# Latent attention on one Trainium2 core: two heads per unit with the values as weights, and an earlier row gather in the experts

### What is the reference?

```python
def mla_mixer(c_q, c_kv, k_rope, q_norm_g, w_qb, kv_norm_g, w_kvb, cos, sin):
    B, S = c_q.shape[0], c_q.shape[1]
    q = (rms_norm(c_q, q_norm_g) @ w_qb).reshape(B, S, MLA_HEADS, MLA_NOPE + MLA_ROPE)   # 8 heads, 64 + 32
...
    kv = (rms_norm(c_kv, kv_norm_g) @ w_kvb).reshape(B, S, MLA_HEADS, MLA_NOPE + MLA_V)  # 64 + 64
    k_nope, v = kv[..., :MLA_NOPE], kv[..., MLA_NOPE:]
...
    def one_block(args):                       # 128 queries against all 1024 keys
        qn, qp = args
        s = (jnp.einsum('bqhd,bkhd->bhqk', qn, k_nope, preferred_element_type=jnp.float32)
             + jnp.einsum('bqhr,bkr->bhqk', qp, k_pe, preferred_element_type=jnp.float32)) * scale
        p = jax.nn.softmax(s, axis=-1)
        return jnp.einsum('bhqk,bkhd->bqhd', p.astype(v.dtype), v)
...
        mo = memory_attention(qm.reshape(B, S, MEM_HEADS, HEAD_DIM), mem, mem_w_kv[i]).reshape(B, S, MEM_WIDTH)
        y = jnp.concatenate([mix, mo], axis=-1) @ w_out
        x = layer_norm(ALPHA * x + y, ln_mix_g[i], ln_mix_b[i])
        f = hierarchical_moe(...)              # top 1 of 4 groups, top 2 of its 8 experts: silu(x Wg) * (x Wu) @ Wd
        x = layer_norm(ALPHA * x + f, ln_ffn_g[i], ln_ffn_b[i])
```

### What does the change do?

The unit is now two heads and one tile of queries, 32 units in all. The product with the values has the 64 columns of values of a head as weights and the transposed probabilities as the moving side (128 columns); the two heads write the two halves of the partitions of one bank. The result so stands transposed, as the output projection wants it, and is kept in `mla_t`; of the six transposes for each tile in the output projection of layer 1, two (the memory part) are left. Since the sum of a query now belongs to a column, the reciprocals are spread over 64 columns for each head, transposed by one TensorE transpose, copied out, and multiplied in on the way out of the bank. Four q and four k buffers take the place of two; heads 0 and 1 are both projected ahead of the loop, and one of eight projection steps stands in each unit of the first three head pairs. The stream is written out without a hardware loop. In the experts the gather of expert e+4 is issued ahead of the scatter of expert e, where it was the gather of e+3.

```diff
--- before.py
+++ after.py
+        recip_wide = sb("recip_wide", [P, 2, DH])
+        recip_t = sb("recip_t", [P, P])
...
-        mix = [ring_at(0, TT, 512), ring_at(0, TT, 768)]
+        mix = [ring_at(0, TT, 512), ring_at(16, TT, GW)]
+        mla_t = ring_at(0, 4, S)
...
-        q_head = ring_at(32, 2, S)
-        k_head = ring_at(40, 2, S)
+        q_heads = [ring_at(kb, S) for kb in (32, 36, 56, 60)]
+        k_heads = [ring_at(kb, S) for kb in (40, 44, 88, 92)]
...
                 gather(2, n0 + 1, 0)
+                gather(3, n0 + 1, 1)
                 for b in range(2):
-                    gather(3 + b, n0 + 1 + b, 1 - b)
+                    gather(4 + b, n0 + 2, b)
                     scatter(b, n0, b, first=l == 0)
                 with pool.Fori(0, (NE - 6) // 2) as i:
                     for b in range(2):
-                        gather(2 * i + 5 + b, n0 + i + 2 + b, 1 - b)
+                        gather(2 * i + 6 + b, n0 + i + 3, b)
                         scatter(2 * i + 2 + b, n0 + i + 1, b)
-                gather(NE - 1, n0 + NE // 2 - 1, 1)
...
-                    for c in range(nct):
-                        last = nc.tensor.transpose(ps[:, 4 + c // 4, (c % 4) * P:(c % 4 + 1) * P], mix[l][:, t, c * P:(c + 1) * P], ident[:])
+                    for c in range(4 - 2 * l):
+                        last = nc.tensor.transpose(ps[:, 4, c * P:(c + 1) * P], mix[l][:, t, c * P:(c + 1) * P], ident[:])
...
-                            last = mm(ps[:, 2 * b + h], mix_t[:, b, c], w_out[l][:, c, h * HALF:(h + 1) * HALF], c == 0, c == nct - 1)
+                            lhsT = mla_t[:, c, t * P:(t + 1) * P] if l == 1 and c < 4 else mix_t[:, b, c - 4 * l]
+                            last = mm(ps[:, 2 * b + h], lhsT, w_out[l][:, c, h * HALF:(h + 1) * HALF], c == 0, c == nct - 1)
...
-                for j in range(4):
-                    head_projection(0, 0, j)
-
-                def step(v, ahead, now, behind):
-                    if ahead:
-                        w = plus(v, 1)
-                        n, b, t = latent_idx(w), w[1] % 2, w[1] % TT
-                        h, hb = 2 * w[0] + w[1] // TT, (w[1] // TT) % 2
-                        if t == 0:
-                            pe.wait_ge(head_act, 4 * h + 4)
-                            pe.wait_ge(head_dve, 2 * h + 2)
-                        pe.wait_ge(probs, u0 + n - 1)
-                        for c in range(2):
-                            last = mm(ps[:, 2 * b + c], q_head[0:QKB, hb, t * P:(t + 1) * P], k_head[0:QKB, hb, c * HALF:(c + 1) * HALF])
-                        last.then_inc(scores, 1)
-                    if now:
-                        n, b, t = latent_idx(v), v[1] % 2, v[1] % TT
-                        pe.wait_ge(probs, u0 + n + 1)
-                        pe.wait_ge(pt_act, u0 + n)
-                        pe.wait_ge(pt_dve, u0 + n)
-                        for c in range(TT):
-                            last = nc.tensor.transpose(ps[:, 4 + c // 4, (c % 4) * P:(c % 4 + 1) * P], prob[:, b, c * P:(c + 1) * P], ident[:])
-                        last.then_inc(probs_t, 1)
-                        if projects(v):
-
-                            head_projection(2 * v[0] + v[1] // TT + 1, (v[1] // TT + 1) % 2, t - 2)
-                    if behind:
-                        w = plus(v, -1)
-                        n, b = latent_idx(w), w[1] % 2
-                        h = 2 * w[0] + w[1] // TT
-                        pe.wait_ge(pt_act, u0 + n + 1)
-                        pe.wait_ge(pt_dve, u0 + n + 1)
-                        pe.wait_ge(o_out, u0 + n)
-                        for c in range(TT):
-                            last = mm(ps[:, 6, b * DH:(b + 1) * DH], prob_t[:, b, c * P:(c + 1) * P], v_b[:, c, bass.ds(h * DH, DH)], c == 0, c == TT - 1)
-                        last.then_inc(pv, 1)
-                latent_pipeline(pe, step)
+                for h in range(2):
+                    for j in range(4):
+                        head_projection(h, j)
+
+                def score(u, hd):
+                    m, t = divmod(u, TT)
+                    h = 2 * m + hd
+                    if t == 0:
+                        pe.wait_ge(head_act, 4 * h + 4)
+                        pe.wait_ge(head_dve, 2 * h + 2)
+                    if u > 0:
+                        pe.wait_ge(probs, u0 + 2 * u + hd - 1)
+                    for c in range(2):
+                        last = mm(ps[:, 2 * hd + c], q_heads[h % 4][0:QKB, t * P:(t + 1) * P], k_heads[h % 4][0:QKB, c * HALF:(c + 1) * HALF])
+                    last.then_inc(scores, 1)
+
+                def turn(u, hd):
+                    n = 2 * u + hd
+                    pe.wait_ge(probs, u0 + n + 1)
+                    pe.wait_ge(pt_act, u0 + n)
+                    pe.wait_ge(pt_dve, u0 + n)
+                    for c in range(TT):
+                        last = nc.tensor.transpose(ps[:, 4 + c // 4, (c % 4) * P:(c % 4 + 1) * P], prob[:, hd, c * P:(c + 1) * P], ident[:])
+                    last.then_inc(probs_t, 1)
+
+                def values(u):
+                    m = u // TT
+                    pe.wait_ge(pt_act, u0 + 2 * u + 2)
+                    pe.wait_ge(pt_dve, u0 + 2 * u + 2)
+                    pe.wait_ge(recip_kept, u + 1)
+                    for c in range(TT):
+                        for hd in range(2):
+                            h = 2 * m + hd
+                            last = mm(ps[DH * hd:DH * hd + DH, 6, 0:P], v_b[:, c, h * DH:(h + 1) * DH], prob_t[:, hd, c * P:(c + 1) * P], c == 0, c == TT - 1)
+                    last.then_inc(pv, 2)
+
+                def reciprocals(u):
+                    pe.wait_ge(den_ready, DEN0["mla"] + 2 * u + 2)
+                    pe.wait_ge(o_out, u0 + 2 * u)
+                    nc.tensor.transpose(ps[:, 6, P:2 * P], recip_wide[:].rearrange("p h c -> p (h c)"), ident[:]).then_inc(recip_ps, 1)
+
+                score(0, 0)
+                score(0, 1)
+                turn(0, 0)
+                for u in range(PAIR_UNITS):
+                    more = u + 1 < PAIR_UNITS
+                    if more:
+                        score(u + 1, 0)
+                    turn(u, 1)
+                    reciprocals(u)
+                    m, t = divmod(u, TT)
+                    if m + 1 < MLA_H // 2:
+                        head_projection(2 * m + 2 + t // 4, t % 4)
+                    if more:
+                        score(u + 1, 1)
+                    values(u)
+                    if more:
+                        turn(u + 1, 0)
...
-            def head_copy(h, hb, j):
+            def head_copy(h, j):
 
                 act.wait_ge(head_ps, 4 * h + j + 1)
-                act.wait_ge(scores, unit0[(1, "mla")] - TT + TT * h)
-                dst = (q_head if j < 2 else k_head)[0:DH, hb, (j % 2) * HALF:(j % 2 + 1) * HALF]
+                if h >= 4:
+                    act.wait_ge(scores, unit0[(1, "mla")] + 2 * TT * (h // 2 - 1))
+                dst = (q_heads if j < 2 else k_heads)[h % 4][0:DH, (j % 2) * HALF:(j % 2 + 1) * HALF]
                 half = j - 2 if j > 2 else 0
                 nc.scalar.copy(dst, ps[half * DH:(half + 1) * DH, 7]).then_inc(head_act, 1)
 
             def latent_attention():
                 u0 = unit0[(1, "mla")]
...
+                def exponentials(u, hd):
+                    n = 2 * u + hd
+                    act.wait_ge(max_ready, u0 + n + 1)
+                    if u > 0:
                         act.wait_ge(probs_t, u0 + n - 1)
-                        nc.scalar.activation(prob[:, b], ps[:, 2 * b:2 * b + 2].rearrange("p a b -> p (a b)"), ACT.Exp,
-                                             bias=neg_max[:, b, 0:1], scale=SCALE_B, accum_out=stat[:, b, 1, 0:1]).then_inc(probs, 1)
-                    if now:
-                        n, b = latent_idx(v), v[1] % 2
-                        act.wait_ge(probs_t, u0 + n + 1)
-                        act.wait_ge(pv, u0 + n - 1)
-                        nc.scalar.copy(prob_t[:, b, 0:HALF], ps[:, 4]).then_inc(pt_act, 1)
-                        if projects(v):
-                            head_copy(2 * v[0] + v[1] // TT + 1, (v[1] // TT + 1) % 2, v[1] % TT - 2)
-                latent_pipeline(act, step)
+                        act.wait_ge(den_ready, DEN0["mla"] + 2 * u)
+                    nc.scalar.activation(prob[:, hd], ps[:, 2 * hd:2 * hd + 2].rearrange("p a b -> p (a b)"), ACT.Exp,
+                                         bias=neg_max[:, hd, 0:1], scale=SCALE_B, accum_out=stat[:, hd, 1, 0:1]).then_inc(probs, 1)
+
+                def turned(u, hd):
+                    n = 2 * u + hd
+                    act.wait_ge(probs_t, u0 + n + 1)
+                    act.wait_ge(pv, u0 + 2 * u)
+                    nc.scalar.copy(prob_t[:, hd, 0:HALF], ps[:, 4]).then_inc(pt_act, 1)
+
+                exponentials(0, 0)
+                exponentials(0, 1)
+                turned(0, 0)
+                for u in range(PAIR_UNITS):
```

(160 more changed lines are left out.)

### What did one profiled run look like?

One profiled execution on the slowest core, in us unless ns is written; L12 is line 12 of the kernel. 1 busy time (PEld: TensorE's weight loads), 2 busy tenths in 40 slices (PEclk: granted clock), 3 DMA queues, 4 the chain that ended last, 5 costly groups with the idle time before them and its releaser, 6 DMA issues. The chain is left out here.

```text
span 2507.4 us, 38419 instructions
## 1 busy us (share of the span) xinstructions
PE 2278.8 (91%) x15351; PEld 1232.9 (49%) x15351; DVE 818.9 (33%) x1819; ACT 465.5 (19%) x943; POOL 345.5 (14%) x401
## 2 busy tenths in 40 slices
PE   8999998868999999987889999989689999999874
PEld 4665667454444444433536777765534444444322
DVE  2132325543121212213625565542431212212116
ACT  0030305220010101101333333332200110101001
POOL 0000000331111111131500000003211111111305
PEclk9999998978999999988989999999789999999997
DMA  9031105256999999976210000010469999999735
GB/s 342 1 112 57 39 0 195 87 203 236 391 384 382 389 383 394 378 295 227 83 50 5 5 2 2 1 68 34 194 252 388 391 381 390 380 390 381 281 149 201
DMA packets 98860, 534.31 MB, mean 213 GB/s; under 512 B 23040, under 2 KB 46880, under 8 KB 73824
## 3 DMA queue, kind: packets, MB, share of 16 engines
q1 hardware_dynamic: 80672, 491.28, 50.2%
q0 software_dynamic: 18112, 41.99, 4.7%
HBM read 510.16 MB, written 41.45 MB: 220 GB/s over the span
## 5 line engine op out<-in xcount | busy, mean ns | idle before, releaser
L837 PE MATMUL banks<-ring,arena 128*32 128x256 f32 (+2 forms) x10080 | 1375.3, 465 | 40.7 <-issue 16.5
L837 PEld LDWEIGHTS banks<-ring,arena 128*32 128x32 f32 (+2 forms) x10080 | 551.1, 125 | 800.5 <-issue 664.4
L837 PE MATMUL banks<-ring 128*128 128x256 f32 (+2 forms) x848 | 311.8, 519 | 4.9 <-issue 3.0
L1807 DVE TENSOR_TENSOR arena<-arena,banks 128x384 f32<-128x384 f32 x65 | 36.0, 554 | 654.2 <-ACT arena L1384 654.2
L837 PE MATMUL banks<-arena 128*128 (+6 forms) x1664 | 214.4, 297 | 16.0 <-DMA arena<-in_mem_w_kv 9.3
L837 PEld LDWEIGHTS banks<-arena 128*128 128x128 f32 (+2 forms) x1664 | 201.6, 200 | 36.5 <-issue 25.3
L837 PEld LDWEIGHTS banks<-ring 128*128 128x128 f32 (+1 forms) x848 | 158.3, 193 | 110.8 <-issue 98.7
L773 POOL DMA_INDIRECT expert_out<-arena,scatter_idx x64 | 61.1, 955 | 884.9 <-DVE arena L1816 812.5
L1384 ACT ACTIVATE arena<-banks 128x384 f32<-128x384 f32 x65 | 31.9, 491 | 782.1 <-PE banks L837 727.1
L730 POOL TENSOR_TENSOR arena<-arena,ln_gb 128x1024 f32<-128x1024 f32 x28 | 69.5, 2483 | 649.9 <-ACT arena L1347 649.9
L1813 DVE COPY arena<-banks 32x256 f32<-32x256 f32 x132 | 56.1, 425 | 282.4 <-PE banks L837 281.5
(11 more groups left out here) (173 smaller groups left out, 1540.6 us busy)
## 6 DMA issues: line engine op xcount, KB each, us to landing
ring<-in_exp_w_gu SPq DMA_DIRECT2D x130, 2048.0 KB, 13.0
ring<-in_exp_w_down SPq DMA_DIRECT2D x65, 2048.0 KB, 18.1
ring<-in_x_t SPq DMA_DIRECT2D x6, 2304.0 KB, 16.2
moe_in<-arena POOLq DMA_DIRECT2D x16, 512.0 KB, 3.0
arena<-expert_out SPq DMA_DIRECT2D x16, 512.0 KB, 4.3
ring<-expert_out SPq DMA_DIRECT2D x16, 512.0 KB, 4.4
ring<-in_a_w_in SPq DMA_DIRECT2D x6, 1024.0 KB, 17.4
arena<-in_a_w_in SPq DMA_DIRECT2D x4, 1024.0 KB, 14.0
```

Source lines behind the costliest of these rows:

```text
L837: return nc.tensor.matmul(out, lhsT, rhs, start=start, stop=stop)
```

### How long did it take before?

| | value |
|---|---|
| time, median of 3 runs | 2511.44 us (2506.68 to 2512.06) |
| the profiled execution | 2509.23 us, span 2507.4 us |
| PE busy in the span | 2278.8 us (91%) |
| latent attention (1320 to 1632 us): PE, DVE, ACT busy of 312 us | 310.67, 187.72, 121.67 us; granted clock 0.99 |
| experts of layer 0 (700 to 1100 us): PE busy of 400 us, share of the DMA engines, GB/s | 384.14 us, 0.96, 382; granted clock 1.00 |
| experts of layer 1 (1840 to 2240 us): the same | 390.23 us, 0.97, 384; granted clock 1.00 |

### Did it help?

The kernel now needs 1.3% less time.

The changed kernel takes 2477.33 us (median of 7 runs, 2471.85 to 2481.3), the kernel before beside it 2509.94 us (8 runs): a ratio of 0.9869, with a 95% interval of 0.9854 to 0.9885. That is 32.6 us less, where 58 us less was forecast.

The account below looks back on a forecast made before the run. The prediction took TensorE to bound latent attention, its products following without a gap. From 2511 us it took 43 (pairs), added 4 (head 1), took 3.5 (output projection) and 16 (gather): 2453 us, range 2436 to 2474.

Parts of the forecast that it names:

- the value products of two heads run at the same time in two halves of the columns: Latent attention: a pair's values fall from 3.46 to about 1.75 us; 1.35 us less a pair, 43 us for 32.
- an estimated 0.25 us for the reciprocals: Latent attention loop: the one transpose that comes back (0.11 us) waits this long for VectorE's copy of the reciprocals.
- about 4 us for projecting head 1 ahead of the loop: Ahead of the attention loop: head 1's projection costs an estimated 4 us, as its copies and rotations are no longer hidden.
- The gather: Experts: an earlier gather removes TensorE's 32.5 us of waits for rows; weights give part back, about 16 us remain.
- The output projection: Output projection: it loses 32 transposes of 0.11 us, 3.5 us less.

### Why was the prediction wrong?

The forecast was 2453 us, with a range of 2436 to 2474; the kernel took 2477.3 us, against 2509.9 us before. Faster was right, the size was not.

**The main cause of what was gained: the value products of two heads run at the same time in two halves of the columns.** The forecast took this from the experts, whose halves and quarters overlap, and put the values of a pair of heads at 1.75 us instead of 3.46 and the whole pair at 1.35 us less, 43 us in all. In the trace the values take 1.90 us and the pair 7.34 instead of 8.76 us, 1.42 us less, or 45.4 us for 32 pairs. That it is the overlap was shown by a run with the same instructions in another order, so that neighbours write the same half: the values of a pair took 3.26 us, and the loop 312.9 us, about as long as the loop before the change (311.7 us) and 38.6 us longer than the changed one (274.3 us). Exchanging the sides alone brings almost nothing: a pass took 0.102 us with 64 columns of weights and 128 moving, and 0.108 us with 128 columns of weights and 64 moving. The Trainium skill says in "TensorEngine Tiling (Array Packing)", section "When to Use Tiling", that weights with a free dimension of 64 allow column tiling by two; the trace agrees, with 3.26 / 1.90 = 1.7 times.

**The step that failed: that TensorE would go through the loop without a pause but for an estimated 0.25 us for the reciprocals.** That wait does not appear in a steady unit, only in the last one (1.0 us). But at each of the three changes of pair, TensorE waits 2.4 us for ScalarE's last copy of the new head's keys, because ScalarE has a copy of transposed probabilities and an exponential ahead of it in its order. This is 7.1 us, and in the profiled execution two of the three pauses were followed by scores and values that ran wholly or in part at half clock, which cost another 5.1 us: 12.2 us where the forecast had nothing. With that copy put first in ScalarE's order, the loop took 262.3 instead of 274.3 us and had no slow row, and the kernel 2462.7 us, 14.6 us less than the changed kernel's first timing and 10.2 us less than its second. The forecast priced a steady unit and left out the one where the buffers of one pair of heads give way to the next.

**The second step that failed: about 4 us for projecting head 1 ahead of the loop.** The stretch ahead of the loop grew from 21.8 to 33.8 us, by 12.0 us; the loop is relieved of that head's three products, 1.71 + 1.71 + 1.01 = 4.4 us, so 7.6 us are the net cost. All projections use one bank, so TensorE waits four times for VectorE's rotation of the product before, 2.9 to 3.05 us each, and its granted clock is 0.50 during the second head. With a bank for each projection the stretch took 16.1 us at full clock, instead of 35.0 us in the changed kernel on the same chip, and the whole kernel 2456.5 instead of 2472.9 us. That run removed the waits and the low clock together and does not tell their shares apart. The forecast gave a bare estimate for the copies and rotations of the head; it left out that TensorE and VectorE take turns over the one bank, and the clock.

**The gather: the mechanism was right, the size a little high.** The forecast was that the earlier gather removes TensorE's wait of 32.5 us for rows, and that nearly full DMA engines give part back through the weights, leaving 16 us. Put into the old kernel alone, the new order brought 12.0 us (2497.04 against 2508.99 us). The waits for rows fell by 26.6 us to 5.9 us and new waits for gate and up weights came to 17.3 us, at the same 382 GB/s in layer 0. In that trace the expert stages are 9.6 us shorter, and 2.4 us of the rest lie in the untouched stretch ahead of the loop, which ran at a higher clock; in the trace of the changed kernel the expert stages are 12.8 us shorter.

**The output projection:** 3.5 us were forecast for 32 transposes less; the whole stretch from the memory scores to the experts is 2.6 us shorter.

In the trace these terms add up: 45.4 (pairs) + 4.4 (head 1 out of the loop) - 12.2 (pauses) = 37.6 us in the loop, where 37.4 were measured, then -12.0 ahead of it, +12.8 in the two expert stages, +2.6 and +2.1 in the rest: 43.1 us, where the spans differ by 42.9 us. Against the forecast's 58 us the trace is thus 15 us short in balance. The pauses are 12.2 us of that. Head 1 (3.6 us), the experts (3.2 us) and the output projection (0.9 us) fell short of their terms by 7.7 us together, of which 2.4 us more from the pairs and 2.1 us in the rest make up 4.5. The seven timed runs lie another 10 us behind the trace.

**What is left between the trace and the timed runs.** The profiled execution of the change took 2466.7 us at a mean granted clock of 0.945; the seven timed ones took 2471.9 to 2481.3 us at 0.940 to 0.944. A mean lower by 0.004 is 0.008 x 2475 = 20 us more at half speed, which costs 10 us at most (an estimate from the two clocks). A second timing of the same kernel gave 2472.9 us (ratio 0.9861), just inside the forecast's range, and its trace has slow rows behind all three pauses, one more than the first; its loop took 276.0 us, not 274.3, and its stretch ahead of the loop 35.0 us, not 33.8. Stages with the same instructions vary in the same way: layer 0 up to the first gathered rows took 571.9 us at a granted clock of 0.94 in the changed kernel's first trace and 577.0 us at 0.92 in the trace of the kernel with the copy of keys put first. How the 10 us are spread over the timed runs stays open, since these have no trace, and so does the reason why the clock falls in one execution and not in another. The Trainium skill, in "TensorE: Matmul & The Clock Gate", section "HAM oscillation — how this bites in real kernels", describes a matmul kernel that waits for a DMA at every step, is throttled again each time and starts the next step slow. The waits there are some 3 to 5 us, longer than the 2.4 us here. The slow rows behind five of the six pauses in the two traces of the changed kernel agree; with the values issued one half at a time, the same three pauses were followed by no slow row, so here a pause alone did not settle it.

### What carries over to other kernels?

When a float32 product has only 64 columns on one side, try that side as the weights, give neighbouring instructions different halves of the columns, and check the order of issue, since the order alone was worth 1.36 us of 3.26 here. After repricing a loop for its steady unit, walk each engine's order through the units where buffers change hands and through the stretch ahead of the loop: a short pause of TensorE can cost more than twice its length (2.37 + 1.90 + 1.45 us in the dearest case of the first trace), as the work behind it may run at half clock. And when a wait on one transfer is removed in a stage whose DMA engines are nearly full, do not count on all of it: of 26.6 us of waits 17.3 came back as waits for another transfer here, and the kernel gained 12.0 us.

### What was not expected of the hardware?

Pauses of equal length were not equally dear. Three pauses of 2.36 or 2.37 us in each of two traces of the same kernel were followed by scores of 1.98, 3.78 and 2.73 us in the one and 2.47, 3.06 and 3.67 us in the other, where 1.88 to 1.98 us are the rows at full clock. With the values issued one half at a time, three pauses of 2.37 us were followed by no slow row at all. The same program so differs by some us from execution to execution (a loop of 274.3 and of 276.0 us) although none of TensorE's waits in the loop is for a transfer.

A short chain in which TensorE and VectorE take turns over one bank kept the granted clock at 0.50 for the 15 us from 1305 to 1320 us, where TensorE was busy for 8.91 us of them; with a bank for each projection the six products of both heads ran in one piece of 9.3 us at 1.00.
